# Eight of 64 row gathers moved into the stage before, and mask building moved ahead of most gathers

## The chip, the cores and the metric

One core of a Trainium2 chip runs the whole program. The metric is the device time of one execution in microseconds, here the median of three runs. A profile of one execution stands beside it.

## What is computed

The reference is two transformer layers of one kind, then two of another, on 256 tokens of width 1024. The change touches one part of it, a layer of 16,384 small experts:

```python
s1 = einsum('thd,hnd->thn', q[:, :, 0], sub_keys_1)   # 8 heads, 128 keys in each half
s2 = einsum('thd,hnd->thn', q[:, :, 1], sub_keys_2)
v1, i1 = top_k(s1, 16);  v2, i2 = top_k(s2, 16)
best, pos = top_k(v1[..., :, None] + v2[..., None, :], 16)   # of 256 candidates
g = softmax(best)
act = gelu(einsum('td,thkd->thk', x, expert_u[idx]))
out = einsum('thk,thkd->td', g * act, expert_v[idx])
```

So each token picks 8 x 16 = 128 experts of 16,384.

## The kernel before

The kernel computes this layer in two ways. For the first 224 tokens (DENSE) it is dense: all 128 chunks of expert_u (128 experts each) are multiplied with the tokens, GELU is applied, a gate that is zero for the experts that were not picked is multiplied in, and the result goes through all 128 chunks of expert_v. For the last 32 tokens (SPARSE) it is sparse: the picked rows are gathered. The 32 tokens times 128 picks are laid out as 128 partitions times 32 slots (SLOTS), so a gather, one indirect DMA of GpSimd, brings 128 rows of 4 KB, one for each partition. 32 gathers bring rows of expert_u, and for each VectorE makes a dot product with the token's row (`expert_dot`, line 2913); 32 more bring rows of expert_v, and VectorE adds each, weighted, to a sum (`expert_row`, line 2966).

The engines' work on the dense side runs in three loops. Weights are fp32 and are multiplied as a high and a low half: for each chunk SyncE loads w_raw into one of four slots, ScalarE rounds it to w_hi (`split`, line 1548), and GpSimd (`rest`, line 2153) or VectorE (`weight_lo`, line 2947) subtracts to get w_lo. A slot is loaded again once both halves are made.

- Chunks 0 to 71 (HALF) of expert_u: TensorE multiplies, VectorE adds two halves of the result (`both_halves`, line 2708, semaphore u_sum), ScalarE applies GELU. Beside it VectorE finds the top 16s.
- The gate stage, STEPS = 56 steps, one for each of the chunks 72 to 127. TensorE goes by pairs: `gates(s)`, `gates(s + 1)` (lines 993 and 994, eight small fp16 matmuls each), then two chunks. VectorE's step s is one sum, two comparisons and two products for the gates of step s + 2 (`first_hot`, `second_hot`, `gate_hots`, lines 2856 to 2872, the last being hot1_lo), and `apply_gates` and `merge` (2884, 2892). GpSimd makes w_lo, three chunks ahead of TensorE. ScalarE copies gates, applies GELU and splits.
- The value stage: 128 chunks of expert_v, for each 8 wide and 8 narrow matmuls (lines 1019, 1023). Here VectorE makes w_lo, and at its iteration n runs `gated_lo(n + 2)` (line 2898, low half of the activations, tile W), `weight_lo` for chunk n + 3, and then a dot or a row if DOT_AT or ROW_AT names n. ScalarE splits chunk n + 3 and then makes the high half of the activations (line 1819). GpSimd has no subtractions and issues the gathers.

Each engine runs its queue in order. The order inside a gather's life: `expert_tile(i)` waits until the tile that it will overwrite has been used (BUFFER_OF says which of five tiles, BEFORE which gather had it last), issues the DMA; `expert_dot(i)` waits for the tile. The indices reach `sparse_in` by four DMAs of ScalarE at step 2 of the gate stage, and the token rows reach sparse_h at step 6; `sparse_ready` multiplies them by a gain once.

Behind its 64 gathers GpSimd builds masks for a later layer (`block_masks`, lines 2135 to 2191, and `spatial_mask`, 2197), each operation waiting for the one ahead of it.

Of the kernel before, what the change touches and what calls it, by code (L numbers as in the profile page):

```python
# [32 lines left out]
U32 = mybir.dt.uint32  # L33
# [5 lines left out]
P = 128  # L39
# [137 lines left out]
DOT_AT = [4 + 54 * j // (SLOTS - 1) for j in range(SLOTS)]  # L177
WEIGHTS_AT = 62
ROW_AT = [63 + 60 * j // (SLOTS - 1) for j in range(SLOTS)]
SPARSE_GELU = 15  # L180


BUFFER_OF = [0, 1, 2] * 3 + [0, 1, 2, 3] * 5 + [0, 1, 4] + [3, 0, 1, 4] * (SLOTS // 4)
# [86 lines left out]
def program(nc, ins, out):  # L270
    ctx = ExitStack()
    with ctx:
# [13 lines left out]
        def upto(name, value):  # L286

            return value + SHARED.get(name, (name, 0))[1]
# [1242 lines left out]
        def _(act):  # L1531
# [197 lines left out]
            def sparse_inputs():  # L1729

                top = slice(P - SPARSE, P)
                act.wait_ge(sem("picks"), upto("picks", 1))
                f(sparse_pack[top, :, SLOTS:2 * SLOTS],
                  tk_bv[top, 1, :, :].rearrange("p h k -> p (h k)").rearrange(
                      "p (g s) -> p g s", g=PARTS), ACT.Copy)
                have_rstd(act, R_QUERY)
                f(sparse_pack[top, :, 2 * SLOTS:PACK],
                  rstd[top, 1:2].unsqueeze(1).to_broadcast([SPARSE, PARTS, 1]),
                  ACT.Copy).then_inc(sem("weights_packed"), 1)
                act.wait_ge(sem("packed"), 1)  # L1740
                act.wait_ge(sem("weights_packed"), 1)
                for g in range(PARTS):
                    nc.scalar.dma_start(sparse_in[g * SPARSE:(g + 1) * SPARSE, :],
                                        sparse_pack[P - SPARSE:P, g, :]).then_inc(
                        sem("sparse_in"), 16)
# [374 lines left out]
        def _(pool):  # L2120
# [209 lines left out]
            def value_stage():  # L2330

                used(pool, U0 + NKEYS - 1)
                pool.wait_ge(sem("sparse_in"), 16 * PARTS)
                for i in range(SLOTS):
                    if i == 2:
                        pool.wait_ge(sem("gained"), 1)
                    expert_tile(i)
                for i in range(SLOTS, 2 * SLOTS):
                    expert_tile(i)
                block_masks()  # L2340
                spatial_mask()
# [3 lines left out]
            while j < len(PLAN):  # L2345
# [23 lines left out]
                if j == U0:  # L2369
                    with pool.Fori(0, NKEYS // 4) as i:  # L2370
                        for q in range(4):
                            rest(U0 + q, i)
                    j = V0
                    continue
# [40 lines left out]
        def _(dve):  # L2415
# [398 lines left out]
            while summed[0] < FILLED_AT:  # L2814
# [5 lines left out]
            v.scalar_tensor_tensor(out=sparse_pack[top, :, 0:SLOTS].bitcast(U32), in0=key_of[0],  # L2820
                                   scalar=float(NKEYS), in1=key_of[1], op0=ALU.mult,
                                   op1=ALU.add).then_inc(sem("packed"), 1)
# [8 lines left out]
            both_halves()  # L2831
# [94 lines left out]
            for s in range(STEPS):  # L2926
                if s:
                    both_halves()
                if s + 2 < STEPS:
                    first_hot(s + 2)  # L2930
                    second_hot(s + 2)
                apply_gates(s)
                if s:
                    merge(s - 1)
                if s + 2 < STEPS:
                    gate_hots(s + 2)
            gated_lo(0, 0, W0)
# [33 lines left out]
            for n in range(NKEYS):  # L2971
# [4 lines left out]
                if n == 0:  # L2976
                    sparse_ready()
# [7 lines left out]
                for i in range(SLOTS):  # L2985
                    if DOT_AT[i] == n:
                        expert_dot(i)
# [499 lines left out]
```

## Time and profile before

| | |
|---|---|
| time, median of 3 runs | 1653.51 us (1652.47 to 1654.69) |
| profiled execution | time 1653.51 us, span 1651.8 us |
| TensorE busy | 1612.2 us, 98% |
| VectorE busy | 1021.3 us, 62% |
| ScalarE busy | 895.6 us, 54% |
| GpSimd busy | 1110.2 us, 67% |
| gate stage | from 427.5 to 597.3 us |
| value stage | from 597.3 to 921.9 us |

The span runs from the first to the last instruction of the profiled execution; 1.7 us of its time lie around it. Busy times are means over a program whose stages differ. A wait counts if TensorE ends up waiting for it.

### The profile page before, as it was taken

What the parts mean: (1) busy time and instruction counts of PE and PEld (TensorE: products, weight loads), DVE (VectorE), ACT (ScalarE), POOL (GpSimd) and SP (SyncE); (2) the same over time, 40 slices, a digit from 0 to 9 for tenths busy, and PEclk for the clock granted to TensorE, in tenths of its full rate; (3) what the DMA queues carried; (4) which work ended last, traced back from release to release, by engine and by line L of the source; (5) the groups of instructions that cost most, each with busy time, mean ns of one, the idle gap of its engine ahead of it and who ended that gap; (6) DMA issues with size and microseconds to landing.
All of it is one profiled execution on the core that took longest, in us unless ns stands there. A gap on an engine that the chain in (4) does not pass through costs nothing.

```text
span 1651.8 us, 30034 instructions
## 1 busy us (share of the span) xinstructions
PE 1612.2 (98%) x9740; PEld 1434.1 (87%) x9740; DVE 1021.3 (62%) x2174; ACT 895.6 (54%) x1633; POOL 1110.2 (67%) x604
## 2 busy tenths in 40 slices
PE   8989999999999999999999999999999999999998
PEld 7867899999999999999999797978888786788887
DVE  6274478997788877888888578552223467432223
ACT  5565555555555554555555568245555656455454
POOL 4815778999877754332224576458888895588886
PEclk9999999999999999999999999999999999999999
DMA  6633545666655568998988452135555563255553
GB/s 223 182 103 124 184 167 191 209 210 203 213 181 172 176 228 327 321 333 308 313 319 303 147 179 92 39 109 190 191 190 178 166 203 105 101 189 193 187 195 118
DMA packets 92531, 320.72 MB, mean 194 GB/s; under 512 B 10528, under 2 KB 10528, under 8 KB 92192
## 3 DMA queue, kind: packets, MB, share of 16 engines
q1 hardware_dynamic: 82272, 284.00, 51.7%
q0 software_dynamic: 9216, 33.56, 5.3%
q10 hardware_dynamic: 960, 2.13, 0.4%
q8 instruction: 43, 0.70, 0.2%
q14 instruction: 40, 0.33, 0.1%
HBM read 318.04 MB, written 1.05 MB: 193 GB/s over the span
## 4 chain that ended last, share of the span: by engine, by line
PE 86%; DVE 5%; ACT 3%; DMA 2%; issue 2%; POOL 2%; ACTq 0%; SPq 0%; DVEq 0%; POOLq 0%
PE col L977 12%; PE acc L679 7%; PE acc L680 7%; PE acc L681 7%; PE col L1332 7%; PE col L981 7%; PE acc L1019 5%; PE col L1336 4%; PE acc L1023 3%; PE col L1019 3%; PE mb L1019 3%; DMA w_raw<-in_expert_v 2%; PE col L1023 1%; PE col L716 1%; PE mb L1023 1%
## 5 line engine op out<-in xcount | busy, mean ns | idle before, releaser
L2153 POOL TENSOR_TENSOR w_lo<-w_raw,w_hi 128x1024 fp32r<-128x1024 f32 (+2 forms) x394 | 932.3, 2382 | 270.6 <-ACT w_hi L1548 242.4
L1548 ACT ACTIVATE w_hi<-w_raw 128x1024 fp32r<-128x1024 f32 (+1 forms) x539 | 565.6, 1052 | 274.7 <-DMA w_raw<-in_expert_v 98.1
L977 PE MATMUL col<-hT,w_hi 128*128 128x448 f32 x1024 | 232.9, 369 | 0.0
L977 PEld LDWEIGHTS col<-hT,w_hi 128*128 128x128 f32 x1024 | 183.1, 189 | 12.3
L2947 DVE TENSOR_TENSOR w_lo<-w_raw,w_hi 128x1024 fp32r<-128x1024 f32 x128 | 156.4, 1223 | 0.2 <-ACT w_hi L1548 0.2
L3236 DVE TENSOR_REDUCE mb<-col 128x256 f32<-128x512 f32 x64 | 44.8, 700 | 180.4 <-PE col L1336 180.4
L981 PEld LDWEIGHTS col<-hT,w_lo 128*128 128x128 f32 x1024 | 133.8, 191 | 4.0
L981 PE MATMUL col<-hT,w_lo 128*128 128x224 f32 x1024 | 133.9, 273 | 0.0
L1332 PE MATMUL col<-hT,w_hi 128*128 128x512 f32 x512 | 128.9, 392 | 1.8 <-DVE hT L2451 1.8
L1019 PE MATMUL acc<-W,w_hi 128*128 128x448 f32 x512 | 127.1, 369 | 1.3 <-DVE W L2898 0.9
L2325 POOL DMA_INDIRECT expert_rows<-in_expert_v,sparse_in x32 | 46.2, 1444 | 118.2 <-DVE W L2898 62.8
L679 PE MATMUL acc<-w_hi,hT 128*128 128x512 f32 (+2 forms) x288 | 110.4, 383 | 7.5 <-DVE w_lo L2517 3.9
L1332 PEld LDWEIGHTS col<-hT,w_hi 128*128 128x128 f32 x512 | 95.9, 188 | 24.2 <-DVE hT L2451 2.5
L2708 DVE TENSOR_REDUCE acc<-col 128x224 f32<-128x448 f32 x128 | 80.9, 632 | 46.7 <-PE col L981 40.6
L680 PE MATMUL acc<-w_lo,hT 128*128 128x512 f32 (+2 forms) x288 | 109.5, 380 | 0.0
L681 PE MATMUL acc<-w_hi,hT 128*128 128x512 f32 (+2 forms) x288 | 109.0, 380 | 0.0
L2004 ACT ACTIVATE H_r<-mb 128x256 f32<-128x256 f32 x64 | 24.7, 385 | 154.4 <-DVE mb L3236 154.4
L2325 POOL DMA_INDIRECT expert_rows<-in_u_rows,sparse_in x32 | 53.8, 1680 | 77.0 <-DVE sparse_dot L2913 66.8
L679 PE MATMUL acc<-w_hi,H_hi 128*128 128x512 f32 x256 | 100.7, 393 | 0.0
L680 PE MATMUL acc<-w_lo,H_hi 128*128 128x512 f32 x256 | 100.3, 392 | 0.0
L681 PE MATMUL acc<-w_hi,H_lo 128*128 128x512 f32 x256 | 99.6, 389 | 0.0
L1019 PEld LDWEIGHTS acc<-W,w_hi 128*128 128x128 f32 x512 | 87.0, 190 | 6.4 <-issue 1.5
(622 smaller groups left out, 3432.6 us busy)
## 6 DMA issues: line engine op xcount, KB each, us to landing
w_raw<-in_expert_u SPq DMA_DIRECT2D x128, 512.0 KB, 3.2
w_raw<-in_expert_v SPq DMA_DIRECT2D x128, 512.0 KB, 6.5
w_raw<-in_w_mlp SPq DMA_DIRECT2D x128, 512.0 KB, 3.2
w_raw<-in_w_in SPq DMA_DIRECT2D x24, 512.0 KB, 3.7
w_raw<-in_w_qkv_o SPq DMA_DIRECT2D x24, 512.0 KB, 3.9
w_raw<-in_w_query SPq DMA_DIRECT2D x16, 512.0 KB, 3.3
w_raw<-in_w_gate SPq DMA_DIRECT2D x16, 512.0 KB, 3.2
w_raw<-in_w_qkv_e SPq DMA_DIRECT2D x12, 512.0 KB, 4.2
```

The source lines that it names most:

```text
L679: mm(o, hi(t), w_hi[:, s, a:b], start=first, stop=False)
L680: mm(o, hi(t), w_lo[:, s, a:b], start=False, stop=False)
L681: m = mm(o, lo(t), w_hi[:, s, a:b], start=False, stop=last)
L977: mm(both, wh[:, k, :], hT[:, :, k, 0:DENSE], start=k == 0, stop=k == KD - 1, skip_group_check=True)
L981: m = mm(both[:, 0, :], wl[:, k, :], hT_hi[:, k, 0:DENSE], start=False, stop=k == KD - 1, skip_group_check=True)
L1019: mm(both_of(v_bank[b]), w_hi[:, slot, b * P:(b + 1) * P], gated, start=opening, stop=closing, skip_group_check=True)
L1023: return mm(v_bank[b][:, 0:DENSE], w_lo[:, slot, b * P:(b + 1) * P], gated[:, 0, :], start=False, stop=closing, skip_group_check=True)
L1332: mm(bank[:, :].rearrange("p (a s) -> p a s", a=2), wh[:, k, :], hT[:, :, k, :], start=k == 0, stop=k == KD - 1, skip_group_check=True)
L1548: f(w_hi[:, s, 0:w], w_raw[:, s, 0:w], ACT.Copy).then_inc(sem(f"hi{s}"), 1)
L2153: g.tensor_tensor(w_lo[:, s, 0:w], w_raw[:, s, 0:w], w_hi[:, s, 0:w].bitcast(F32), ALU.subtract).then_inc(sem(f"lo{s}"), 1)
L2325: g.indirect_dma_start(expert_rows[b][:, :], None, ins[name], bass.IndirectOffsetOnAxis(ap=sparse_in[:, j:j + 1].bitcast(U32), axis=0)).th ...
L2947: v.tensor_tensor(w_lo[:, s, :], w_raw[:, s, :], w_hi[:, s, :].bitcast(F32), ALU.subtract).then_inc(sem(f"lo{s}"), 1)
```

## The change

Eight of the 32 gathers of expert_u rows, with their dots, move into the gate stage: gather i goes out on GpSimd behind its subtraction for step 14 + 4i, and the dot stands at the end of VectorE's step 15 + 4i. All eight use tile 2. `sparse_ready` moves from iteration 0 of the value stage to step 10 of the gate stage. In the value stage three gathers go out, then the masks are built, and then come the other gathers; spatial_mask stays last. Dots and rows get new places (DOT_AT from chunk 2 to 46, the weights at 56, rows from 57 to 119). Two small copies into sparse_pack move from ScalarE to VectorE, ahead of gH, and one both_halves between gL and i1T is left out there, so that its sum comes one place later.

```diff
-DOT_AT = [4 + 54 * j // (SLOTS - 1) for j in range(SLOTS)]
-WEIGHTS_AT = 62
-ROW_AT = [63 + 60 * j // (SLOTS - 1) for j in range(SLOTS)]
-SPARSE_GELU = 15
-BUFFER_OF = [0, 1, 2] * 3 + [0, 1, 2, 3] * 5 + [0, 1, 4] + [3, 0, 1, 4] * (SLOTS // 4)
+EARLY = 8
+GATHER_STEP = [14 + 4 * i for i in range(EARLY)]
+DOT_STEP = [15 + 4 * i for i in range(EARLY)]
+DOT_AT = [2 + 46 * i // (SLOTS - EARLY) for i in range(SLOTS - EARLY)]
+WEIGHTS_AT = 56
+ROW_AT = [57 + 64 * j // SLOTS for j in range(SLOTS)]
+SPARSE_GELU = 14
+BUFFER_OF = [2] * EARLY + [0, 1, 2] * 2 + [0, 1, 2, 3] * 4 + [0, 1] + [3, 4, 0, 1] * (SLOTS // 4)
...
             def sparse_inputs():
-                top = slice(P - SPARSE, P)
-                act.wait_ge(sem("picks"), upto("picks", 1))
-                f(sparse_pack[top, :, SLOTS:2 * SLOTS],
-                  tk_bv[top, 1, :, :].rearrange(...), ACT.Copy)
-                have_rstd(act, R_QUERY)
-                f(sparse_pack[top, :, 2 * SLOTS:PACK],
-                  rstd[top, 1:2].unsqueeze(1).to_broadcast([SPARSE, PARTS, 1]),
-                  ACT.Copy).then_inc(sem("weights_packed"), 1)
                 act.wait_ge(sem("packed"), 1)
-                act.wait_ge(sem("weights_packed"), 1)
...
             def value_stage():
                 used(pool, U0 + NKEYS - 1)
-                pool.wait_ge(sem("sparse_in"), 16 * PARTS)
-                for i in range(SLOTS):
-                    if i == 2:
-                        pool.wait_ge(sem("gained"), 1)
+                for i in range(EARLY, EARLY + 3):
+                    expert_tile(i)
+                block_masks()
+                for i in range(EARLY + 3, SLOTS):
                     expert_tile(i)
                 for i in range(SLOTS, 2 * SLOTS):
                     expert_tile(i)
-                block_masks()
                 spatial_mask()
...
-                    with pool.Fori(0, NKEYS // 4) as i:
+                    with pool.Fori(0, HALF // 4) as i:
                         for q in range(4):
                             rest(U0 + q, i)
+                    for n in range(HALF, NKEYS):
+                        rest(U0 + n % 4, n // 4)
+                        if n - HALF in GATHER_STEP:
+                            if n - HALF == GATHER_STEP[0]:
+                                pool.wait_ge(sem("sparse_in"), 16 * PARTS)
+                                pool.wait_ge(sem("gained"), 1)
+                            expert_tile(GATHER_STEP.index(n - HALF))
...
-            v.scalar_tensor_tensor(out=sparse_pack[top, :, 0:SLOTS].bitcast(U32), ...,
-                                   op1=ALU.add).then_inc(sem("packed"), 1)
+            then(v.scalar_tensor_tensor(out=sparse_pack[top, :, 0:SLOTS].bitcast(U32), ...,
+                                        op1=ALU.add))
+            then(v.tensor_copy(sparse_pack[top, :, SLOTS:2 * SLOTS],
+                               tk_bv[top, 1, :, :].rearrange(...)))
+            have_rstd(dve, R_QUERY)
+            then(v.tensor_copy(sparse_pack[top, :, 2 * SLOTS:PACK],
+                               over(rstd[top, 1:2], [SPARSE, PARTS, 1], 1)), "packed")
...
             then(v.scalar_tensor_tensor(out=gL[:, :, :], ...))
-            both_halves()
             then(v.tensor_copy(i1T[:, :, :], twice(mb[0][:, SEQ:2 * SEQ])), "pk_E")
...
                 if s + 2 < STEPS:
                     gate_hots(s + 2)
+                if s == 10:
+                    sparse_ready()
+                if s in DOT_STEP:
+                    expert_dot(DOT_STEP.index(s))
...
-                if n == 0:
-                    sparse_ready()
...
-                for i in range(SLOTS):
+                for i in range(SLOTS - EARLY):
                     if DOT_AT[i] == n:
-                        expert_dot(i)
+                        expert_dot(EARLY + i)
```

## Rows read from the trace of the kernel before

**Rows 1.** Timeline, gate stage: start us, us, engine, line, operation [idle before <-releaser].

```profile
473.94 0.63 DVE L2708 TENSOR_REDUCE acc<-col 128x224 f32<-128x448 f32 x1 [0.94 <-PE col L981]
...
533.94 0.63 DVE L2708 TENSOR_REDUCE acc<-col 128x224 f32<-128x448 f32 x1 [0.73 <-PE col L981]
...
536.05 2.39 POOL L2153 TENSOR_TENSOR w_lo<-w_raw,w_hi 128x1024 fp32r<-128x1024 f32 x1 [1.01 <-ACT w_hi L1548]
536.22 0.41 DVE L2872 TENSOR_TENSOR hot_lo<-is,acc 128x512 f16<-128x512 f16 x1
...
536.72 0.22 PE L993 MATMUL mb<-hot_hi,hot 128*128 128x128 f16 x1
...
538.65 2.40 POOL L2153 TENSOR_TENSOR w_lo<-w_raw,w_hi 128x1024 fp32r<-128x1024 f32 x1 [0.21 <-ACT w_hi L1548]
...
539.94 0.63 DVE L2708 TENSOR_REDUCE acc<-col 128x224 f32<-128x448 f32 x1 [0.70 <-PE col L981]
```

**Rows 2.** Timeline, value stage: its start, then its last chunks.

```profile
600.11 0.97 PE L1019 MATMUL acc<-W,w_hi 128*128 128x448 f32 x4
...
600.68 1.25 POOL L2325 DMA_INDIRECT expert_rows<-in_u_rows,sparse_in  x1 [0.19 <-issue]
...
604.20 1.12 POOL L2325 DMA_INDIRECT expert_rows<-in_u_rows,sparse_in  x1 [0.30 <-issue]
...
610.91 0.39 DVE L2898 TENSOR_TENSOR W<-act_e,W 128x224 fp32r<-128x224 f32 x1 [2.63 <-ACT W L1819]
...
906.63 0.99 PE L1019 MATMUL acc<-W,w_hi 128*128 128x448 f32 x4
...
919.20 0.38 PE L1019 MATMUL acc<-W,w_hi 128*128 128x448 f32 x1
```

**Rows 3.** Timeline, value stage: ScalarE and TensorE at a wait for a load.

```profile
649.01 1.06 ACT L1548 ACTIVATE w_hi<-w_raw 128x1024 fp32r<-128x1024 f32 x1 [4.37 <-DMA w_raw<-in_expert_v]
...
651.00 1.07 PE L1019 MATMUL acc<-W,w_hi 128*128 128x448 f32 x4 [0.47 <-DVE W L2898]
```

**Rows 4.** Windows: stretch, length, busy us and instructions by engine, PEclk, DMA share, GB/s.

```profile
650.00:700.00 50.00, 49.06 (x310) 46.30 (x310) 42.31 (x63) 27.02 (x42) 18.45 (x12) 1.00 0.92 329
```

**Rows 5.** Timeline, gate stage, steps 2 to 5: ScalarE, its queue, TensorE.

```profile
433.26 0.31 ACT L1733 ACTIVATE sparse_pack<-tk_bv 32x128 f32<-32x128 f32 x1
...
433.75 2.52 ACTq L1743 DMA_DIRECT2D sparse_in<-sparse_pack  x4
...
440.72 0.23 PE L993 MATMUL mb<-hot_hi,hot 128*128 128x128 f16 x1 [0.57 <-DVE hot_lo L2872]
```

**Rows 6.** Timeline, VectorE ahead of the gate stage: the sum that moves.

```profile
420.21 0.63 DVE L2708 TENSOR_REDUCE acc<-col 128x224 f32<-128x448 f32 x1 [0.40 <-PE col L981]
```

**Rows 7.** Timeline, VectorE, value stage: a dot and what follows it.

```profile
612.35 1.22 DVE L2913 CUSTOM_DVE_ANT_0 expert_rows<-expert_rows,sparse_h 128x1024 f32<-128x1024 f32 x1
...
613.50 0.39 DVE L2898 TENSOR_TENSOR W<-act_e,W 128x224 fp32r<-128x224 f32 x1
```

**Rows 8.** The gathers' line, three windows: 597:640, 640:740, 740:900.

```profile
DMA to landing us min/median/max: 8.2/9.0/10.0
...
DMA to landing us min/median/max: 6.3/8.5/9.2
...
DMA to landing us min/median/max: 4.9/8.2/9.4
```

**Rows 9.** Timeline, GpSimd: first operation of the masks, and the one behind them.

```profile
895.64 0.43 POOL L2135 MEMSET causal<- 128x384 f32 x1
...
914.62 1.50 POOL L2197 TENSOR_SCALAR_AFFINE_SELECT WST<-WST 128x512 f32<-128x512 f32 x1
```

**Rows 10.** Windows of 2 us in a later attention stage.

```profile
1402.00:1404.00 2.00, 0.83 (x5) 0.31 (x3) 1.97 (x7) 2.00 (x12) 0.50 (x1) 1.00 0.25 18
...
1406.00:1408.00 2.00, 1.01 (x6) 0.92 (x6) 0.97 (x3) 0.78 (x4) 0.00 (x0) 0.50 0.00 0
...
1410.00:1412.00 2.00, 1.84 (x10) 1.28 (x8) 1.41 (x5) 1.30 (x7) 1.02 (x2) 0.68 0.00 0
```

More of the change, by code:

```diff
@@ L1729, in sparse_inputs @@
             def sparse_inputs():
-                top = slice(P - SPARSE, P)
-                act.wait_ge(sem("picks"), upto("picks", 1))
-                f(sparse_pack[top, :, SLOTS:2 * SLOTS],
-                  tk_bv[top, 1, :, :].rearrange("p h k -> p (h k)").rearrange(
-                      "p (g s) -> p g s", g=PARTS), ACT.Copy)
-                have_rstd(act, R_QUERY)
-                f(sparse_pack[top, :, 2 * SLOTS:PACK],
-                  rstd[top, 1:2].unsqueeze(1).to_broadcast([SPARSE, PARTS, 1]),
-                  ACT.Copy).then_inc(sem("weights_packed"), 1)
                 act.wait_ge(sem("packed"), 1)
-                act.wait_ge(sem("weights_packed"), 1)
                 for g in range(PARTS):
@@ L2819, in _ @@
                 "p (g s) -> p g s", g=PARTS) for m in range(2)]
-            v.scalar_tensor_tensor(out=sparse_pack[top, :, 0:SLOTS].bitcast(U32), in0=key_of[0],
-                                   scalar=float(NKEYS), in1=key_of[1], op0=ALU.mult,
-                                   op1=ALU.add).then_inc(sem("packed"), 1)
+            then(v.scalar_tensor_tensor(out=sparse_pack[top, :, 0:SLOTS].bitcast(U32), in0=key_of[0],
+                                        scalar=float(NKEYS), in1=key_of[1], op0=ALU.mult,
+                                        op1=ALU.add))
+            then(v.tensor_copy(sparse_pack[top, :, SLOTS:2 * SLOTS],
+                               tk_bv[top, 1, :, :].rearrange("p h k -> p (h k)").rearrange(
+                                   "p (g s) -> p g s", g=PARTS)))
+            have_rstd(dve, R_QUERY)
+            then(v.tensor_copy(sparse_pack[top, :, 2 * SLOTS:PACK],
+                               over(rstd[top, 1:2], [SPARSE, PARTS, 1], 1)), "packed")
             dve.wait_ge(sem("pk_T"), upto("pk_T", 1))
```

## The prediction, made before the change was run

> **What bounds the kernel now.** I read the busy shares first (the table above), then the windows by stage, then the timeline of three places: a pair of steps of the gate stage, the start of the value stage, its end. The reader is to see one thing in each: how long TensorE waits, and for whom.
>
> TensorE is busy for 98% of the span. So any gain must come out of its few waits, and any new wait costs its full length. I number the steps s and the chunks n as the code does, and call the loop over the 56 steps the gate stage and the 128 chunks of expert_v the value stage.
>
> In the gate stage two steps take 539.94 - 533.94 = 6.00 us [rows 1], set by TensorE: VectorE waits for it once in a pair of steps, 0.94 us at step 15, 0.73 and 0.70 us at steps 35 and 37. An odd step of VectorE starts when the pair's first chunk is done, and its last product hot1_lo is wanted by the second gates of the next pair. At step 35 it ends at 536.22 + 0.41 = 536.63 and those gates start at 536.72. Little slack: the semaphore takes some 0.06 of the 0.09.
>
> In the value stage chunk 1 starts at 600.11 and a chunk takes (919.20 - 906.63) / 5 = 2.514 us, chunk 122 to chunk 127 [rows 2]. From chunk 1 to 127 that would be 126 x 2.514 = 316.7 us; it took 319.1. So TensorE loses only 2.4 us there, at four places like the one at 651.00, where ScalarE had waited 4.37 us for a load of expert_v [rows 3]. The loads are slow because the DMA engines are 92% busy with them and the gathers [rows 4]. 2.4 us is the most that relief of the DMA in this stage can give.
>
> **The change part by part.** It moves eight of the 64 gathers, with their dots, to steps 15 to 43 of the gate stage, moves the product that readies the token rows to step 10, moves the masks of GpSimd from behind the last gather to behind the third gather of the value stage, moves two small copies from ScalarE to VectorE, and lets one sum run later.
>
> *Copies and the late sum.* ScalarE issues four DMAs in 2.52 us at step 2; VectorE waits for a GELU behind them, and TensorE for VectorE until 440.72 [rows 5]. Its pace would have had these gates at 439.98 (first gates of the pair at 439.53, second 0.45 later, as at 536.27 and 536.72), so that is 0.74 us. The two copies ahead of the DMAs took 433.75 - 433.26 = 0.5 us; without them the wait shrinks to some 0.25: -0.5 us. On VectorE the two copies stand ahead of gH. No row shows them there. They have 128 and 4 elements, a product of 512 takes 0.41 us [rows 1] and the sum of 448 takes 0.63 [rows 6]; each also waits for its own end, so I take 0.6 us for both, bounds 0.3 and 1.5. The sum that ended at 420.21 + 0.63 = 420.84 now stands behind gH, gL, i1T and i2T, and ends near 422.5, when TensorE wants it; the next is some 0.3 to 0.4 later than wanted. +0.5 us. The two cancel: 0, bounds -0.5 and +1.5.
>
> *Eight dots in the gate stage.* A dot takes 613.50 - 612.35 = 1.15 us start to start [rows 7]. It stands behind an odd step. The even step behind it has slack, so the delay is felt at the next odd one: 1.15 less the wait of VectorE that it uses up. At step 17 that is 1.15 - 0.93 = 0.22, less a slack of about 0.2: nothing. At step 37 it is 1.15 - 0.70 = 0.45, slack 0.03: 0.4 us of TensorE. In a line between and beyond: 0.0, 0.1, 0.2, 0.25, 0.35, 0.4, 0.5, 0.5 = 2.3 us. Over the four steps to the next dot VectorE has two waits, 1.4 us and more, so nothing adds up. Bounds: 0.5 (if the slack is larger than read) and 8 x 1.15 = 9.2 (no cover at all). The product at step 10 (1.15 us too) stands behind an even step with 0.96 us of wait behind it: 0.
>
> *Eight gathers on GpSimd in the gate stage.* GpSimd subtracts two chunks of 2.4 us in a pair and waits 1.01 + 0.21 us [rows 1], 2.4 us over four steps. A gather holds it 0.94 to 1.98 us, plus 0.3. That fits, and it works ahead of TensorE: the low half that it ends at 536.05 + 2.39 = 538.44 is that of step 38, whose matmuls come a whole pair of steps later, so a gather of 2 us costs nothing. What could be late is the tile: gather 6 goes out near 538.7, and its dot comes at 548.5, 9.8 us later, against 6.3 to 10.0 us to landing in the value stage, where the DMA is busier [rows 8]. 0, upper bound counted in the 9.2. The queue of SyncE waits for GpSimd's low half before it reloads a slot, so those loads start up to 2.3 us later; ScalarE wants them nearly two pairs later.
>
> *The masks.* This is the term that decides. In the value stage GpSimd issues gathers in order. Before, three went out from 600.68 on, the third at 604.20, done at 605.3 [rows 2]. Now these are gathers 8, 9 and 10, and then come the masks. In the trace they take from 895.64 to 914.62, 19.0 us, each operation waiting for the one ahead [rows 9]. Then they were free: GpSimd had nothing left to do that anyone wanted. Now gathers 11 to 31 stand behind them. Gather 11 goes out at 605.3 + 19.0 + 0.3 = 624.6. It lands 6.3 us later at the least of that phase, median 8.5 [rows 8]; I take 6.3, since VectorE, which stands still, has stopped the reloads that it competes with. 630.9. Its dot is due at iteration n = 7 of VectorE, which reaches it near 620 (iteration 4 began at 610.91 [rows 2], three more at 2.514, and 1.6 for the two subtractions ahead of the dot), and behind the dot in the same queue stand the low halves of W for chunk 10 and of the weights for chunk 11. Chunk 10 was to start at 600.11 + 9 x 2.514 = 622.7. It gets its low half at 630.9 + 1.15 + 0.39 = 632.4. TensorE stands 9.7 us. (Dot 8 at n = 2 is late as well: gather 8 lands at 600.68 + 9.0 = 609.7, the low half behind the dot at 611.2 where 610.2 was wanted. That 1 us is part of the 9.7, as both are counted from the same pace.) Bounds: masks of 16 us, since VectorE is idle for the last of them, and a landing of 4.9, the least of all, give 5.3; 20.5 us (the spatial mask's 1.5 added) and 10.0 us give 15. Behind the stall the reloads start again all at once, which I put at +0.4 us (0 to 1.5).
>
> *The clock.* In the trace TensorE was busy 0.83 us of a stretch of 2 us, and then the granted clock was 0.50, its level of 1.2 GHz, and it was back at 1.00 (2.4 GHz) within 1410:1412, whose mean is 0.68 [rows 10]: some 5 to 7 us, I take 6.5. An idle stretch of 9.7 us is far emptier than that. Of 6.5 us at half clock half is lost, 3.3 us, if all of it lies behind the stall; as a part will pass while TensorE still stands, I take 1.7. Lower bound 0.
>
> The Trainium skill speaks against this change here: "TensorE: Matmul & The Clock Gate", section "Part 1: The HAM clock gate", has an idle TensorE fall to the lower of its two levels and come back only after it has been busy again. The trace agrees as to the fall, with the 0.50 above. By that rule the clock term can't be zero once the stall is there.
>
> *Relief of the DMA.* 24 dots over chunks 2 to 46 instead of 32 over 4 to 58, and rows every 2.0 chunks: of the 2.4 us lost I take 2.2 as gained. Bounds 0 and 2.4. The end of the stage (last row at chunk 119 instead of 123) gives nothing: no wait for it is in the trace.
>
> *Sum.* 0 + 2.3 + 9.7 + 0.4 + 1.7 - 2.2 = 11.9 us. The profiled execution had a span of 1651.8 us and a time of 1653.51 us, which is also the median of the runs. 1653.5 + 11.9 = 1665.4 us.
>
> **The rivals.**
>
> A. *The relief wins: faster.* Here the stall is not there, and the value stage loses nothing. Then 1653.5 - 2.4 + 2.3 is no gain; only with the dots hidden as well does it give 1651.1, and with the 0.5 us at step 3, 1650.6. It needs gather 11 out by about 614, so that it has landed near 620.3: masks of no more than 8.4 us where 19.0 were measured. For it: ScalarE's waits for loads are long, up to the 4.37 us above. Against it: they reach TensorE only with 2.4 us. Chance 0.04.
>
> B. *No change.* A short stall, say 3 us, against the relief and half the dots' cost: 1653.5 + 3 + 1 - 2.2 = 1655.3. It needs masks and landing together shorter by 6.7 us than the rows say. Chance 0.05.
>
> C. *The gate stage gives way.* Each dot costs its full 1.15 us, or VectorE waits for tiles there: 9.2 instead of 2.3, 1672.3 us. It decides once a gather holds GpSimd over 2.4 us, or lands later than 9.8 us. For it: VectorE waits only 0.70 us in 6 there, with 0.03 us of slack at step 37. Against it: GpSimd's subtraction takes 2.4 us beside the fp16 products of VectorE, as elsewhere. Chance 0.1.
>
> The Trainium skill, "SBUF — State Buffer", section "SBUF: two separate sides", says that GpSimd and a VectorE operation with two SBUF inputs lock each other out. It would lengthen the masks beside VectorE's subtractions of the value stage. The trace has them beside those very subtractions already, so the 19.0 us hold it.
>
> D. *A longer stall.* Gather landing at its median 8.5 and 3.3 us for the clock: 1665.4 + 2.2 + 1.6 = 1669.2. Chance 0.2.
>
> **How the numbers follow.** My forecast, the stall near 9.7 us with some of the clock's loss, has 0.61; A 0.04, B 0.05, C 0.1, D 0.2. The range reaches from 1659 (the stall at 5.3 and the clock unchanged give 1653.5 + 2.3 + 5.3 + 0.4 - 2.2 = 1659.3) to 1671, between D and C. Within 0.2% (3.3 us, about what a measurement of this kernel can tell from no change) lie B and part of A: 0.06. Faster 0.03, slower 0.91.
>
> **What would show it.** One wait of TensorE of 7 to 10 us some 25 us into the value stage, released by VectorE's low half of W, itself behind a dot that waited for a gather; GpSimd's masks just ahead of that gather; a granted clock of 0.5 for a few us behind it. Waits of TensorE for hot1_lo of 0.2 to 0.5 us after the later dots of the gate stage, none after the first. Fewer waits of ScalarE for expert_v. The prediction is wrong if the masks run far shorter at their new place, if the gather lands in 3 us, or if VectorE gets to dot 11 late for another reason.

## The result, and the profile after

The changed kernel is slower: 1680.84 us (median of 4 runs, 1679.87 to 1681.15) against 1652.99 us for the kernel before (4 runs beside it), a ratio of 1.0166 with a 95% interval of 1.0148 to 1.0183. That is 27.9 us more, where the prediction had 11.9 and a range that ended at 1671. The direction was right and the size was not. Of the ten executions of the kernel of experiment 6 two took 2630 and 9042 us, for which no run here shows a cause; its median counts them and its ratio doesn't.

Four marks in TensorE's timeline cut the span into stretches: the transposes of the keys' codes (L751 before, L754 after), the first gates of step 0 (L993, L996), the first value matmul into mb (L1019, L1022), and the fold matmul (L1061, L1064), which in the kernel before lies 1.7 us behind the 921.9 of the table above. All times are us, each from one profiled execution. That of the changed kernel took 1683.74 us, 2.9 us more than its median, so the spans differ by 30.2 us where the times differ by 27.9.

| | before | after | difference |
|---|---|---|---|
| span | 1651.8 | 1682.0 | 30.2 |
| start to transposes | 416.79 | 417.54 | 0.75 |
| transposes to first gates (the copies) | 10.74 | 17.18 | 6.44 |
| gate stage | 169.78 | 186.61 | 16.83 |
| value stage | 326.31 | 331.95 | 5.64 |
| fold to end | 728.18 | 728.72 | 0.54 |

The change touches nothing in the first and the last stretch; what they differ by is the spread between two executions. More than half of the loss lies in the gate stage, and a fifth just ahead of it, at two places where the prediction had put 2.3 and 0.

**Waits.** TensorE's waits from 416 to 955 us in the changed kernel: engine, line waited for, us in total, times, the longest.

```profile
PE mb L996 <- DVE hot_lo L2876: 12.4, 9, 1.7
PE acc L1022 <- issue: 5.5, 1, 5.5
PE col L980 <- DVE acc L2707: 5.4, 8, 4.0
```

Three causes can be told apart. The nine waits for hot_lo are one for each dot of the gate stage and one for the product at step 10. The 5.5 us is the stall in the value stage. The 4.0 us is a single wait ahead of the gate stage, for a sum of VectorE; the other seven waits for a sum, 0.2 us each, lie in the gate stage, behind the dots. A matmul normally starts before the one ahead of it has ended (the small gates start 0.06 us apart and take 0.22 each), so a stop costs more than the idle time listed here (5.5 us listed, 5.7 us late at the stall); what a stage loses is read from its length. Before, TensorE waited for hot_lo once, in the step of [rows 5].

**The gate stage.** Operations of VectorE and GpSimd from 430 to 596 us, by form: count | busy, mean ns of one | idle before. The last row is the dot in the value stage, 622 to 955 us.

```profile
L2917 DVE CUSTOM_DVE_ANT_0 expert_rows<-expert_rows,sparse_h 128x1024 f32<-128x1024 f32 x8 | 23.7, 2969 | 0.0
L2908 DVE TENSOR_TENSOR sparse_h<-sparse_h,sparse_sum 128x1024 f32<-128x1024 f32 x1 | 3.2, 3187 | 0.0
L2146 POOL TENSOR_TENSOR w_lo<-w_raw,w_hi 128x1024 fp32r<-128x1024 f32 x36 | 85.9, 2388 | 22.3 <-ACT w_hi L1551 21.7
...
L2917 DVE CUSTOM_DVE_ANT_0 expert_rows<-expert_rows,sparse_h 128x1024 f32<-128x1024 f32 x24 | 29.3, 1223 | 8.4 <-DMA expert_rows<-in_u_rows,sparse_in 8.4
```

The same dot on the same shapes takes 2969 ns here and 1223 ns in the value stage. GpSimd's subtraction takes 2388 ns, as ever. Where the extra time comes from shows in the timeline of the product and of the first dot, with GpSimd beside them (start us, us, engine, line, operation, idle before):

```profile
467.06 2.40 POOL L2146 TENSOR_TENSOR w_lo<-w_raw,w_hi 128x1024 fp32r<-128x1024 f32 x1 [0.16 <-ACT w_hi L1551]
...
467.35 3.19 DVE L2908 TENSOR_TENSOR sparse_h<-sparse_h,sparse_sum 128x1024 f32<-128x1024 f32 x1
...
472.99 0.23 PE L996 MATMUL mb<-hot_hi,hot 128*128 128x128 f16 x1 [1.65 <-DVE hot_lo L2876]
...
484.33 2.38 POOL L2146 TENSOR_TENSOR w_lo<-w_raw,w_hi 128x1024 fp32r<-128x1024 f32 x1 [0.79 <-ACT w_hi L1551]
...
485.01 2.78 DVE L2917 CUSTOM_DVE_ANT_0 expert_rows<-expert_rows,sparse_h 128x1024 f32<-128x1024 f32 x1
```

GpSimd's subtraction ends at 467.06 + 2.40 = 469.46, the product at 470.54: 1.08 us later. The other one ends at 486.71, the dot at 487.79: 1.08 us later again. In the trace all nine operations end 1.08 us behind the end of the subtraction beside them, wherever in it they were issued. So the operation of VectorE was issued while the subtraction ran, stood still until it was done, and then took about its own time. The step's products stand behind it, and TensorE's next gates wait 1.65 us for them (472.99).

**Ahead of the gate stage.** Timeline of GpSimd, VectorE and TensorE:

```profile
411.51 12.20 POOL L2146 TENSOR_TENSOR w_lo<-w_raw,w_hi 128x1024 fp32r<-128x1024 f32 x5 [1.85 <-ACT w_hi L1551]
...
419.15 2.31 DVE L2822 COPY sparse_pack<-tk_bv 32x128 f32<-32x128 f32 x1
421.50 2.25 DVE L2826 COPY sparse_pack<-rstd 32x4 f32<-32x4 f32 x1
423.78 0.69 DVE L2833 TENSOR_SCALAR gH<-mb 128x512 f16<-128x512 f32 x1
...
426.68 0.63 DVE L2707 TENSOR_REDUCE acc<-col 128x224 f32<-128x448 f32 x1
...
427.37 3.36 PE L980 MATMUL col<-hT,w_hi 128*128 128x448 f32 x8 [3.98 <-DVE acc L2707]
```

A copy of four elements in each of 32 partitions takes 2.25 us. GpSimd makes five subtractions in 12.20 us, 2.44 each, so the last two end near 421.3 and at 423.71; the copies end at 421.46 and 423.75. Between two of these whole subtractions the trace shows no gap, and a copy got in all the same. The sum, which before ran at 420.21 [rows 6], now comes at 426.68, and TensorE waits 3.98 us for it. Behind that wait it runs at half clock; windows of 2 us:

```profile
428.00:430.00 2.00, 2.00 (x7) 1.80 (x6) 1.97 (x6) 0.65 (x1) 1.27 (x1) 0.50 0.00 0
430.00:432.00 2.00, 2.00 (x10) 1.92 (x9) 1.40 (x5) 1.30 (x2) 1.61 (x2) 0.50 0.00 0
432.00:434.00 2.00, 2.00 (x12) 1.87 (x12) 0.63 (x1) 0.94 (x2) 1.90 (x1) 0.96 0.73 258
```

The granted clock is 0.50 (1.2 GHz) in the first two and near its full level in the third: some 4.8 us of matmuls, from 427.37 on, at half clock. 3.98 us of wait plus some 2.4 of slow matmuls make the 6.4 us.

**The value stage.** The masks, the gather behind them, its dot, and chunks 9 to 11 of TensorE:

```profile
628.27 0.43 POOL L2128 MEMSET causal<- 128x384 f32 x1
...
645.36 0.96 POOL L2318 DMA_INDIRECT expert_rows<-in_u_rows,sparse_in  x1 [0.56 <-POOL masks L2184]
...
650.78 1.23 DVE L2917 CUSTOM_DVE_ANT_0 expert_rows<-expert_rows,sparse_h 128x1024 f32<-128x1024 f32 x1 [7.21 <-DMA expert_rows<-in_u_rows,sparse_in]
...
644.23 0.99 PE L1022 MATMUL acc<-W,w_hi 128*128 128x448 f32 x4
...
652.42 1.83 PE L1022 MATMUL acc<-W,w_hi 128*128 128x448 f32 x4 [5.52 <-issue]
...
657.22 1.08 PE L1022 MATMUL acc<-W,w_hi 128*128 128x448 f32 x4
```

This is the predicted stall at the predicted chunk, behind the predicted chain. Chunk 10 was due at 644.23 + 2.51 = 646.74 and began at 652.42: 5.7 us. It then took 657.22 - 652.42 = 4.80 us instead of 2.51, so the clock cost 2.3 us.

### The profile page after: what moved, and what is told of

It reads as the page before. It is cut to its first block, busy times and chain, and to the rows that moved or that the text cites. A ratio compares the mean times of both kernels' runs of the same rounds, so it can differ in the third digit from the quotient of the medians.

```text
span 1682.0 us, 29977 instructions
## 1 busy us (share of the span) xinstructions
PE 1619.4 (96%) x9740; PEld 1438.8 (86%) x9740; DVE 1041.9 (62%) x2176; ACT 895.5 (53%) x1631; POOL 1105.4 (66%) x604
## 4 chain that ended last, share of the span: by engine, by line
PE 84%; DVE 9%; issue 3%; ACT 2%; POOL 2%; DMA 0%; DVEq 0%; SPq 0%; POOLq 0%; ACTq 0%
PE col L980 10%; PE acc L682 7%; PE acc L683 7%; PE acc L684 7%; PE col L1335 7%; PE acc L1022 6%; PE col L984 5%; PE col L1339 4%; PE acc L1026 3%; PE col L1022 3%; PE mb L1022 3%; PE col L1026 2%; PE mb L1026 2%; PE col L719 1%; DVE expert_rows L2917 1%
## 5 line engine op out<-in xcount | busy, mean ns | idle before, releaser
L2318 POOL DMA_INDIRECT expert_rows<-in_expert_v,sparse_in x32 | 53.7, 1679 | 129.8 <-DVE W L2902 78.8
L1022 PE MATMUL acc<-W,w_hi 128*128 128x448 f32 x512 | 127.7, 371 | 5.5 <-issue 5.5
L1022 PEld LDWEIGHTS acc<-W,w_hi 128*128 128x128 f32 x512 | 87.7, 191 | 10.1 <-issue 5.7
L2902 DVE TENSOR_TENSOR W<-act_e,W 128x224 fp32r<-128x224 f32 x128 | 50.2, 393 | 60.5 <-ACT W L1812 60.0
```

What stands on the lines that cost most here:

```text
L1022: mm(both_of(v_bank[b]), w_hi[:, slot, b * P:(b + 1) * P], gated, start=opening, stop=closing, skip_group_check=True)
```

## The experiments

The expectations go by letters. **L**: VectorE's operations on SBUF data are locked out while a GpSimd subtraction runs, and go on at its end. **L'**, which came later: they are locked out until GpSimd has a gap between two operations. The other letters are rivals in which GpSimd has no part, each told in the expectation that brings it in.

**1. Copies back on ScalarE.** The late sum stays late.

```diff
-            then(v.tensor_copy(sparse_pack[top, :, SLOTS:2 * SLOTS],
...
+                f(sparse_pack[top, :, SLOTS:2 * SLOTS],
+                  tk_bv[top, 1, :, :].rearrange("p h k -> p (h k)").rearrange(
+                      "p (g s) -> p g s", g=PARTS), ACT.Copy)
...
```

> The changed kernel with the two small copies on ScalarE again; the late sum, the early dots and the early masks stay. Theory L (the copies on VectorE waited for GpSimd's subtraction, 2.31 and 2.25 us each, and TensorE stood 3.98 us for it with a half clock behind): TensorE's wait ahead of the gate stage falls from 4 us to under 0.5, the clock stays at 1.00 there, and the time falls by 5 to 7 us, to 1674 to 1676. Theory M (the sum that runs later is the cause, not the copies): the wait stays at 3 us or more and the time falls by less than 2 us. By L step 2 costs TensorE its 0.7 us again.

Measured: 1676.41 us (1675.27 to 1676.71), ratio 1.0146 (1.0129 to 1.0163); span 1674.5. Transposes to first gates take 10.75 us, against 10.74 before and 17.18 after. So the copies cost 6.4 us (7.1 in experiment 2, which keeps them and took 17.80 there) and the late sum costs nothing, since it is still there. Theory M fell. The gate stage takes 187.47 us instead of 186.61: with the copies back ahead of ScalarE's four DMAs, the wait of [rows 5] is back, 0.9 us. The median time is 4.4 us lower than that of the changed kernel where 5 to 7 were expected; the two stretches give 6.4 - 0.9 = 5.5. Executions of one kernel lie 1 to 5 us apart, so the stretches are the finer measure.

**2. Masks back behind the last gather.**

```diff
-                for i in range(EARLY, EARLY + 3):
-                    expert_tile(i)
-                block_masks()
-                for i in range(EARLY + 3, SLOTS):
+                for i in range(EARLY, SLOTS):
                     expert_tile(i)
                 for i in range(SLOTS, 2 * SLOTS):
                     expert_tile(i)
+                block_masks()
```

> The changed kernel with the masks behind the last gather again; the rest stays. If the masks alone made the stall of the value stage (5.7 us and 2.3 us of half clock behind it), the wait for dot 11 is gone, the clock stays at 1.00 from chunk 10 on, and the time falls by 7 to 8 us, to 1673 or 1674; TensorE then loses under 1 us in the value stage, against 2.4 before the change. If the gather itself was late for DMA traffic, a wait of some us for dot 11 stays and the time falls by less than 4 us.

Measured: 1675.35 us (1674.17 to 1679.44), ratio 1.0147 (1.013 to 1.0165); span 1673.3. The value stage takes 323.89 us instead of 331.95. The masks cost 8.06 us: 5.7 of stall and 2.3 of clock. The 5.5 us wait is gone from TensorE's list, and the other waits of the changed kernel stay. The median time fell by 5.5 us, where 7 to 8 were expected.

**3. Both back: only the eight dots are early.**

> The changed kernel with the copies on ScalarE and the masks last: what is left is the eight gathers and dots and the product in the gate stage, with the late sum. If the three costs are separate they add: 1680.8 - 6 - 8 = 1667, 14 us above the kernel before. The recorded prediction gave this part 2.3 us, so 1655 or less, which the trace of the changed kernel already speaks against.

Measured: 1669.28 us (1668.84 to 1671.27), ratio 1.0108 (1.0091 to 1.0125); span 1667.1. Stretches: 10.73, 187.42 and 323.88 us. By the stretches the two effects add; the median time is 11.6 us lower than that of the changed kernel. What is left is the gate stage, 187.42 - 169.78 = 17.6 us, more than the 9.2 us that eight dots of 1.15 us could cost with no cover at all. Experiments 4 to 7 start from this kernel.

**4. GpSimd's subtraction in four parts, back to back.** The steps of the gate stage alone.

```diff
-                g.tensor_tensor(w_lo[:, s, 0:w], w_raw[:, s, 0:w], w_hi[:, s, 0:w].bitcast(F32),
-                                ALU.subtract).then_inc(sem(f"lo{s}"), 1)
+                for part in range(parts):
+                    c = slice(part * w // parts, (part + 1) * w // parts)
+                    x = g.tensor_tensor(w_lo[:, s, c], w_raw[:, s, c], w_hi[:, s, c].bitcast(F32),
+                                        ALU.subtract)
+                x.then_inc(sem(f"lo{s}"), 1)
```

> As the one with only the dots early, but GpSimd makes the low half of a chunk in four operations of 256 columns instead of one of 1024 in the gate stage. Theory L (VectorE's operation with two SBUF inputs waits until GpSimd's running operation ends, and then runs at its full speed): the wait is at most one quarter, some 0.6 us, so a dot takes 1.2 to 1.9 us instead of 2.8 to 3.1, and the time falls by 6 to 11 us, to 1656 to 1661. Theory S (the two share the memory's bandwidth, or the dot is slow because of the gathers' DMA traffic): the dots stay at 2.8 to 3.1 us and the time at 1667.

Measured: 1668.32 us (1666.43 to 1670.82), ratio 1.0103 (1.0086 to 1.012); span 1664.7, gate stage 185.11 us. Almost nothing is gained. Timeline at the first dot, then all dots of the gate stage with their duration (ns, least, median, most):

```profile
475.08 5.86 POOL L2158 TENSOR_TENSOR w_lo<-w_raw,w_hi 128x256 fp32r<-128x256 f32 x7
...
476.65 3.72 DVE L2922 CUSTOM_DVE_ANT_0 expert_rows<-expert_rows,sparse_h 128x1024 f32<-128x1024 f32 x1
...
L2922 DVE CUSTOM_DVE_ANT_0 expert_rows<-expert_rows,sparse_h x8: 1281/2799/5136, 476.6 to 572.5; 128x1024 f32<-128x1024 f32 x8
```

Seven short operations in 5.86 us, and the dot waited some 2.5 us across several of their ends. In order the eight dots took 3.72, 1.52, 1.88, 5.14, 1.35, 4.27, 1.28 and 4.10 us. For the four long ones the end of an operation wasn't enough while the next one was already there: theory L fell in its first form, and L' was put in its place. But the four short ones got in without any gap, as the second dot shows:

```profile
491.02 1.52 DVE L2922 CUSTOM_DVE_ANT_0 expert_rows<-expert_rows,sparse_h 128x1024 f32<-128x1024 f32 x1
491.42 3.11 POOL L2158 TENSOR_TENSOR w_lo<-w_raw,w_hi 128x256 fp32r<-128x256 f32 x3
```

Three parts take 3.11 us there instead of some 2.1, since now GpSimd waited for the dot. The trace has a pattern: the three dots that were issued while the first part of a chunk's subtraction ran got in at its end (1.28 to 1.52 us). Of the five issued later in a chunk one got in at the end of the part that was about to begin (1.88), and four stood through three ends or more. Why is open.

**5. The subtraction beside the gates on 128 columns only.** This leaves out the other 896 columns of w_lo for the chunks of the gate stage.

```diff
-                w = PLAN[j][4]
+                w = w or PLAN[j][4]
...
-                        rest(U0 + n % 4, n // 4)
+                        rest(U0 + n % 4, n // 4, P)
```

> As the one with only the dots early, but in the gate stage GpSimd subtracts only the first 128 of 1024 columns of each chunk; the other 896 columns of w_lo are left out, so the output is not the reference's. Theory L' (VectorE's operation with two SBUF inputs waits until GpSimd has a gap between tensor operations, not only until the running one ends: with four quarters back to back a dot still waited 2.5 us): GpSimd is nearly always free, so the dots take 1.2 to 1.6 us and the gate stage 170 to 174 us against 187.4, near the 2.3 us that the recorded prediction gave the dots. Theory D (dots are slow there for the gathers' traffic): 2.8 us and more, 187 us.

Measured, one run: 1654.34 us; span 1652.6, gate stage 171.45 us. VectorE does exactly what it did in experiment 3, GpSimd issues the same gathers and as many operations, and the stage is 16.0 us shorter:

```profile
477.76 0.46 POOL L2156 TENSOR_TENSOR w_lo<-w_raw,w_hi 128x128 fp32r<-128x128 f32 x1 [3.00 <-ACT w_hi L1551]
...
478.09 1.22 DVE L2919 CUSTOM_DVE_ANT_0 expert_rows<-expert_rows,sparse_h 128x1024 f32<-128x1024 f32 x1
```

The dot takes 1.22 us, and TensorE's waits for hot_lo fall from 13.0 to 1.4 us. Without the lock the eight dots cost 171.45 - 169.78 = 1.7 us, where the prediction had worked out 2.3. Theory D fell: the gathers are all still there.

**6. Parts with gaps.** All the work is done; beside each dot the subtraction is in four parts, and GpSimd waits for the end of each before it issues the next.

```diff
+                    if part < parts - 1:
+                        gap[0] += 1
+                        x.then_inc(sem("part"), 1)
+                        pool.wait_ge(sem("part"), gap[0])
...
+                        beside = n - HALF == 13 or (n - HALF >= 14 and (n - HALF) % 4 == 2)
+                        rest(U0 + n % 4, n // 4, 4 if beside else 1)
```

> As the one with only the dots early, but the one subtraction that runs beside each dot is made in four quarters, and GpSimd waits for the end of each before it issues the next. Theory L' (a gap lets VectorE in): the dots take 1.2 to 2.0 us instead of 2.8 to 3.1, the gate stage 175 to 180 us instead of 187.4, the time 1657 to 1662. Theory L in its first form, where the end of an operation is enough, or any theory of shared bandwidth, gives the same as four quarters back to back: dots from 1.5 to 5 us and 185 us.

Measured: 1655.8 us, ratio 1.0018 (1.0007 to 1.0028); span 1653.0, gate stage 172.99 us. By form, 430 to 596 us:

```profile
L2929 DVE CUSTOM_DVE_ANT_0 expert_rows<-expert_rows,sparse_h 128x1024 f32<-128x1024 f32 x8 | 11.3, 1409 | 0.0
...
L2160 POOL TENSOR_TENSOR w_lo<-w_raw,w_hi 128x1024 fp32r<-128x1024 f32 x32 | 76.1, 2401 | 2.0 <-ACT w_hi L1551 1.7
L2160 POOL TENSOR_TENSOR w_lo<-w_raw,w_hi 128x256 fp32r<-128x256 f32 x40 | 36.4, 911 | 4.8 <-ACT w_hi L1551 2.2
```

The dots take 1409 ns in the mean (1248 to 1590), and 14.4 of the 17.6 us are back. The four parts without a gap, in experiment 4, gave 2.3. I had expected 175 to 180 us, too pessimistic. That the gap made the difference isn't shown, though. The two kernels differ in a second thing: here only the subtractions beside a dot are cut, and in the trace every one of the eight dots is issued while the first of the four parts runs and gets in at its end. The dots of experiment 4 that were issued at that place took as little, 1.28 to 1.52 us, with no gap. A run with the same parts at the same places and no wait between them would tell; there is none. So L' isn't proven. What both forms of L share, that an operation of VectorE on SBUF data can't run beside a subtraction of GpSimd, is what experiments 5, 7 and 8 test.

**7. The dot where GpSimd happens to pause.** It stands ahead of the step's last products.

```diff
+                if s == 11:
+                    sparse_ready()
+                if s in DOT_STEP:
+                    expert_dot(DOT_STEP.index(s))
                 apply_gates(s)
...
-                if s == 10:
-                    sparse_ready()
-                if s in DOT_STEP:
-                    expert_dot(DOT_STEP.index(s))
```

> As the one with only the dots early, but a dot stands inside VectorE's odd step, ahead of the gating product, and the product that readies the token rows likewise at step 11. GpSimd's subtraction of the pair begins about 1 us after that place, behind a gap of 1 us. Theory L': the dot finds the gap and takes 1.2 to 1.5 us; it delays hot1_lo by its full length, so TensorE loses about 1.1 us for each of nine operations: the gate stage takes 180 us, against 187.4 with the dots at the end of the step. If the place beside GpSimd's work did not matter, a dot would still take 2.8 us and the stage 195 us.

Measured: 1661.7 us (1660.25 to 1661.91), ratio 1.0053 (1.0038 to 1.0069); span 1658.5, gate stage 179.02 us.

```profile
475.85 1.21 DVE L2919 CUSTOM_DVE_ANT_0 expert_rows<-expert_rows,sparse_h 128x1024 f32<-128x1024 f32 x1
476.76 2.54 POOL L2156 TENSOR_TENSOR w_lo<-w_raw,w_hi 128x1024 fp32r<-128x1024 f32 x1 [1.07 <-ACT w_hi L1551]
```

Every dot takes 1.22 us although GpSimd's subtractions are whole: begun in a gap, it isn't hindered, and the subtraction behind it is a little longer (2.54 instead of 2.39). The stage is still 179.02 - 169.78 = 9.2 us longer than before: at this place the products that TensorE waits for stand behind the dot. In the trace the pairs of steps with one of the nine operations (eight dots and the product at step 11) are longer than their neighbours by 0.88 to 1.13 us, nearing the operation's full length of 1.15 as the stage goes on. That the sum equals the prediction's upper bound, 8 x 1.15, is chance: it is nine times 1.03. At the end of the step, where most of that length would be covered, the lock makes the same operations cost 17.6.

**8. The changed kernel whole, with short subtractions.** Copies, masks and dots are as changed. All the subtractions of GpSimd for expert_u, those beside the copies too, cover the first 128 columns only; the other 896 columns of w_lo are left out.

```diff
                         for q in range(4):
-                            rest(U0 + q, i)
+                            rest(U0 + q, i, P)
...
-                        rest(U0 + n % 4, n // 4)
+                        rest(U0 + n % 4, n // 4, P)
```

> The changed kernel with copies, masks, gathers and dots all as changed, but each GpSimd subtraction for expert_u's low half made on the first 128 columns only (this leaves out the other 896 columns of the low half of all 128 chunks). Theory L' (a VectorE operation that needs the port that GpSimd holds waits until GpSimd has a gap): the two copies ahead of gH fall from 2.31 and 2.25 us to under 0.7 together, the first gates come 0 to 0.7 us after their time (10.7 to 11.4 us after the transposes, instead of 17.2), the gate stage takes 171 to 172 us instead of 186.6, and the value stage stays at 332 us with its masks: span 1661 to 1663 us. Theory S (the copies are slow by their own nature, 32 partitions and fp32 or a broadcast source): the copies keep 4.5 us and the span is 1667 to 1669 us.

Measured: 1658.87 us (1658.75 to 1660.9), ratio 1.0046 (1.0031 to 1.006); span 1657.1. Stretches: 10.73, 170.82 and 330.52 us.

```profile
417.87 0.22 DVE L2822 COPY sparse_pack<-tk_bv 32x128 f32<-32x128 f32 x1
418.13 0.17 DVE L2826 COPY sparse_pack<-rstd 32x4 f32<-32x4 f32 x1
```

The copies fall from 2.31 and 2.25 us to 0.22 and 0.17, and the 6.4 us ahead of the gate stage are gone with the copies still on VectorE. Theory S fell. The gate stage is 15.8 us shorter; 8 x (2.97 - 1.22) + (3.19 - 1.24) = 15.95 us is what its nine operations lost. The value stage keeps its masks and stays long, 1.5 us below the 332 expected; its stall is 4.6 us. The span, 1657.1, lies 3.9 us below the range expected, 1661 to 1663: that range is more than its own parts add up to, some 1659 to 1660.

**9 and 10. Towards a faster kernel: the kernel before with ScalarE's DMAs spread,** first alone, then with the dots of the value stage over chunks 4 to 62 and the rows over 67 to 125 too.

```diff
...
+                if s in (3, 4, 5, 6):
+                    sparse_input(s - 3)
-                if s == 6:
+                if s == 9:
                     sparse_tokens()
...
-DOT_AT = [4 + 54 * j // (SLOTS - 1) for j in range(SLOTS)]
+DOT_AT = [4 + 58 * j // (SLOTS - 1) for j in range(SLOTS)]
...
```

> The kernel before, with ScalarE's four DMAs of the indices issued one a step at steps 3 to 6 and the five of the token rows at step 9, instead of at steps 2 and 6. TensorE waited 0.74 us for the four DMAs together in the kernel before. If that wait was theirs, the gate stage falls from 169.8 to 169.1 us and the time by 0.7 us; if not, no change.

> The kernel before with the four index DMAs of ScalarE spread over the steps 3 to 6 and the token DMAs at step 9, and with the dots of the value stage over chunks 4 to 62 instead of 4 to 58, and the rows 67 to 125 instead of 63 to 123. If the 2.4 us that the value stage lost in the kernel before are waits for loads of expert_v in the phase of the densest gathers, an even spacing removes them: the stage takes 323.9 us, the whole 1649.3 us of span, 1651.0. If the end of the stage becomes late (rows up to chunk 125), TensorE waits a few us at the fold matmul and the kernel is no faster than before. Both theories of the lock expect nothing here: neither moves an operation of VectorE in the gate stage.

Measured: 1651.03 us, ratio 0.9992 (0.9983 to 1.0001), and 1653.12 us, ratio 1.0005 (0.9996 to 1.0013). Spreading the DMAs takes the 0.74 us of [rows 5] out of the gate stage (169.04 us), but in the time neither kernel can be told from the one before. The first run told something else. Its value stage is that of the kernel before, line for line, and took 323.89 us where the profiled execution of before took 326.31. That is the length that experiments 2 to 7 had with 24 dots in the stage instead of 32. So the 2.4 us of [rows 3] are not in every execution, and that the change wins them isn't shown; the runs of before lie 4 to 5 us apart themselves. The second run, with the even spacing that was to give a value stage of 323.9 us, took 324.63 us there: the spacing gained nothing.

No version here beats the kernel before.

## Why the prediction was wrong

**The eight dots in the gate stage: the step that failed.** Predicted 2.3 us, bounds 0.5 and 9.2; measured 17.6 (experiment 3; 16.8 in the changed kernel itself, whose copies no longer stand on ScalarE). The step took "1.15 us start to start" from [rows 7], in the value stage. That row was read correctly and came from the wrong neighbourhood: the value stage's low halves are VectorE's own work (610.91 and on, in the trace of before), and GpSimd makes none there. In the gate stage GpSimd is in a subtraction for 4.8 of 6.0 us [rows 1], and a dot that is issued during one stands at least until its end. The reasoning on slack was sound: with the subtractions short it costs 1.7 us, near the 2.3. The bounds did not hold because both used the same 1.15.

The warning was in the prediction itself. Rival C held "as elsewhere" against this: the fp16 products of VectorE don't lengthen the subtraction. But those products have one operand in the tiles acc or mb, which lie in PSUM. A dot has both in SBUF, and none of the rows shown has such an operation beside a GpSimd subtraction. The trace of before does have them, in other stages. The first two lines are GpSimd and VectorE in a later attention stage, the third sums up all operations of that line of VectorE (ns, least, median, most), the fourth the operation that stood just ahead of the copies' new place:

```profile
1380.18 2.35 POOL L2153 TENSOR_TENSOR w_lo<-w_raw,w_hi 128x1024 fp32r<-128x1024 f32 x1 [5.21 <-ACT w_hi L1548]
1380.36 2.19 DVE L3383 SCALAR_TENSOR_TENSOR sum<-stat,sum 128x2 f32<-128x2 f32 x1
...
L3383 DVE SCALAR_TENSOR_TENSOR sum<-stat,sum x8: 220/222/2185, 1380.4 to 1408.7; 128x2 f32<-128x2 f32 x8
...
417.65 0.71 DVE L2820 SCALAR_TENSOR_TENSOR sparse_pack<-tk_sel 32x128 uint32<-32x128 f32 x1
```

An operation on two elements a partition takes 0.22 us, and 2.19 us where a subtraction has just begun beside it: it ends at 1382.55, the subtraction at 1382.53. The last one takes 0.71 us beside a subtraction, and 0.29 in experiment 8. A median hides this; the least and the most, side by side, show it. For an operation that the rows don't show in the new place, the value of the old place was no bound.

The runs bear out a rule of the Trainium skill, "SBUF — State Buffer", section "SBUF: two separate sides": a VectorE operation with two SBUF inputs and a GpSimd operation exclude each other, and the one that began first keeps the port to its end. The prediction applied it to the masks alone, whose 19.0 us held it already. This case's rows agree, with 2.97 against 1.22 us for a dot, and 1.21 us with the subtraction behind it prolonged where the dot began first. They add one thing: in experiment 4, with GpSimd's next instruction ready, four of eight dots stood through three or more ends of GpSimd's instructions, and four did not.

**Copies and the late sum.** Predicted 0, bounds -0.5 and +1.5. The late sum does cost nothing, and the copies' leaving ScalarE gives back 0.8 to 0.9 us in the gate stage (0.5 predicted). The prediction had charged the two moves +0.5 us; unhindered they cost nothing (10.73 us in experiment 8). But on VectorE the copies took 4.6 us, not 0.6, for the same reason, and TensorE lost 6.4 with the clock. This is the second step that failed: 6.4 - 0.9 = 5.5 us against an upper bound of 1.5. The rows it used were operations on PSUM; unhindered the copies take 0.39 us together, so the estimate of their work held.

**Gathers on GpSimd.** Predicted 0 and right: the gathers hold GpSimd 0.95 to 1.26 us, 0.99 in the mean, and no tile is late. With the short subtractions, 8 gathers and 8 dots cost 1.7 us together.

**The masks.** Predicted 9.7 + 0.4 us of stall, lower bound 5.3; measured 5.7. The chain is the predicted one: masks, gather 11, dot 11, chunk 10. Three durations were shorter. The masks ran from 628.27 to 644.81, 16.5 us instead of 19.0 [rows 9]. The gather landed 5.4 us after its issue instead of 6.3 [rows 8]. And the third gather of the stage went out at 627.33, 6.0 us after the first value matmul, against 6.9 before [rows 2], and was done 1.1 us earlier by that clock. Together that is 4.5 us, less 0.3 for a longer pause behind the masks. The lower bound had reckoned with masks of 16 us and a landing of 4.9; of the two ends I took the later ones. The 6.3 itself was misread: it is the least of 640 to 740 us, and a gather sent at 624.6 belongs to the first window of [rows 8], with 8.2 to 10.0. By its own row the stall would have come out at 11.6 us or more, so its nearness to the measured one owes something to luck. The reason given, reloads that stop, isn't seen either: the DMA engines were 75 to 91% busy from 646 to 650 us. The 0.4 us for the reloads behind the stall measured 0.1, what 5.7 and 2.3 leave of 8.06.

**The clock.** Predicted 1.7 us, bounds 0 and 3.3; measured 2.3. A second fall, behind the wait for the copies, cost some 2.4 more, and wasn't foreseen as the wait wasn't.

**Relief of the DMA.** Predicted -2.2 us. The profiles show -2.4 (326.31 against 323.89 in experiment 2), but the kernel of experiment 9 shows the same with nothing moved. Open.

Sum of the measured: 6.4 + 16.8 + 5.7 + 2.3 - 2.4 = 28.8 us, and with the 1.3 us of the untouched stretches the 30.2 us between the two spans, within 0.1. Rival C (chance 0.1) named the right stage, by 9.2 us and another mechanism, and gave 1672.3.

## What to carry to other kernels

A duration holds for the neighbours that it was measured beside. Compare the least and the most of an operation's durations, not its median: the trace of before had the lock in it. Before you move an operation of VectorE into another stage, look at what GpSimd does there, and where the operands of the operations that already share that stage lie; if each of them has an operand in PSUM and the newcomer reads SBUF alone, price it at the rest of GpSimd's operation plus its own time. If it must go there, start it in a pause of GpSimd (experiment 7), or cut GpSimd's operation beside it: four parts with a wait between them, beside the dots alone, won back 14.4 of 17.6 us. All subtractions in four without waits won 2.3. Whether the wait or the place decides wasn't tested.

## What the runs showed of the hardware that was not expected

- A copy of 32x4 elements took 2.25 us beside GpSimd's subtractions and 0.17 us without them. The cost went by what the copy waited for, not by what it moved, and a copy with a single input was subject to it too.
- The operations on 128x512 fp16 with an operand in PSUM kept their 0.41 us beside the same subtractions.
- GpSimd's operations issued one behind the other without a wait kept four of eight dots out through three or more of their ends: one for 2.5 us, and one took 5.1 us, though each of these operations takes some 0.7 us. The other four dots took 1.28 to 1.88 us. Whole subtractions without a gap between them let a copy in at each end.
- A wait of 4.0 us and one of 5.7 us were each followed by some 5 us of matmuls at a granted clock of 0.50, which cost another 2.4 and 2.3 us.
